# A low-rank decay product in two float32 passes, or as one bf16 matmul over six groups of rows

## The diff under test

The product becomes one bf16 matmul. z is held as its bf16 value (high) in rows 0 to 31 and again from row 96, as the bf16 value of the remainder (mid) in rows 32 to 63, and of what is left then (low) in rows 64 to 95. `wa2s` holds parts of the weights in groups of 16 rows, picked by the columns of `parts`: high in rows 0, 32 and 64, mid in rows 16 and 48, low in row 96. So the six groups pair (z, w) as high-high, high-mid, mid-high, mid-mid, low-high and high-low. The columns of `wz` are repeated so that the z matmuls write all groups at once. The bias leaves the product and enters ScalarE's exp as `bias=nba`. ScalarE copies z twice (bf16 and float32), GpSimd makes the parts of z in six operations a block, VectorE makes `wa2s` once a layer inside stage B, and z is made one step earlier (steps begin at -7).

```diff
         sgug_c = rc([128, 4], F32)
-        wa2a = rc([128, 512], F32)
-        e16 = rc([128, 1], F32)
+        wa2s = rc([128, 512], BF16)
+        parts = rc([128, 3], F32)
+        ba_c = rc([128, 4], F32)
+        nba = rc([128, 4], F32)
         modcs = [rc([128, 24, 2], F32) for _ in range(2)]
...
         ekr = [r([128, 512], F32) for _ in range(2)]
-        zlT = r([128, 512], F32)
+        zpt = [r([128, 512], BF16) for _ in range(2)]
         qtb = [r([128, 4, 512], BF16) for _ in range(2)]
...
         junkc = [r([128, 256], BF16) for _ in range(2)]
+        zf = r([128, 512], F32)
+        r = Region(arena, EX_O, ARENA_B)
+        wa2f = r([128, 512], F32)
+        wa2p = r([128, 512], BF16)
...
             turn["six"] = 0
-            for name in ("zl", "q", "k", "vc"):
+            for name in ("q", "k", "vc"):
                 pe.wait_ge(*at("w", l, name))
-            pe.wait_ge(*at("wa2", l))
-            for s in range(-6, NTILE + 1):
+            pe.wait_ge(*at("zlrep", l))
+            pe.wait_ge(*at("wa2s", l))
+            for s in range(-7, NTILE + 1):
                 t = s
...
                     bi, h, c0, Wd, tl = unit(u)
-                    pe.wait_ge(*at("C.z", l, bi))
+                    pe.wait_ge(*at("C.zs", l, bi))
                     b = fill(pe, "six", ("C.p", l, u), ("C.exp", l, u))
-                    pe.matmul(banks[b][:, 0:Wd], lhsT=wa2a[:, h * 128:(h + 1) * 128], rhs=zlT[:, 0:Wd], start=True,
+                    pe.matmul(banks[b][:, 0:Wd], lhsT=wa2s[:, h * 128:(h + 1) * 128], rhs=zpt[bi % 2][:, 0:Wd], start=True,
                               stop=True).then_inc(*ev("pe_C", "C.full.p", l, u))
-                if (s + 6) % 4 == 0 and (s + 6) // 4 < 5:
-                    bi = (s + 6) // 4
+                if (s + 7) % 4 == 0 and (s + 7) // 4 < 5:
+                    bi = (s + 7) // 4
                     c0, Wd, tl = BLOCKS[bi]
...
                     act.wait_ge(*at("O.store", 0, t))
-            for s in range(-6, NTILE + 1):
+            for s in range(-7, NTILE + 1):
                 t = s
...
                         act.wait_ge(*at("C.el", l, u - 3))
-                    act.activation(out=L, in_=banks[bank("C.p", l, u)][:, 0:Wd], func=AF.Exp, scale=-1.0).then_inc(
-                        *ev("act_C", "C.exp", l, u))
+                    act.activation(out=L, in_=banks[bank("C.p", l, u)][:, 0:Wd], func=AF.Exp, scale=-1.0,
+                                   bias=nba[:, h:h + 1]).then_inc(*ev("act_C", "C.exp", l, u))
                     act.wait_ge(*at("C.exp", l, u))
...
                             *ev("act_C", "C.v", l, s + 1, hf))
-                if (s + 6) % 4 == 0 and (s + 6) // 4 < 5:
-                    bi = (s + 6) // 4
+                if (s + 7) % 4 == 0 and (s + 7) // 4 < 5:
+                    bi = (s + 7) // 4
                     Wd = BLOCKS[bi][1]
                     act.wait_ge(*at("C.full.z", l, bi))
+                    if bi >= 2:
+                        act.wait_ge(*at("C.full.p", l, 4 * bi - 5))
+                    act.activation(out=zpt[bi % 2][:, 0:Wd], in_=banks[bank("C.z", l, bi)][:, 0:Wd],
+                                   func=AF.Copy).then_inc(*ev("act_C", "C.z", l, bi))
                     if bi >= 1:
-                        act.wait_ge(*at("C.full.p", l, 4 * bi - 1))
-                    act.activation(out=zlT[:, 0:Wd], in_=banks[bank("C.z", l, bi)][:, 0:Wd], func=AF.Identity,
-                                   bias=e16).then_inc(*ev("act_C", "C.z", l, bi))
+                        act.wait_ge(*at("C.zs", l, bi - 1))
+                    act.activation(out=zf[:, 0:Wd], in_=banks[bank("C.z", l, bi)][:, 0:Wd],
+                                   func=AF.Copy).then_inc(*ev("act_C", "C.z", l, bi))
                 if 0 <= s - 1 < NTILE:
...
+        def dve_wa2(dve, l):
+            dve.wait_ge(*at("wa2", l))
+            dve.wait_ge(*at("k.ident"))
+            if l == 1:
+                dve.wait_ge(*at("C.exp", 0, 19))
+                dve.wait_ge(*at("C.full.p", 0, 19))
+            dve.tensor_scalar(out=nba, in0=ba_c, scalar1=-1.0, scalar2=None, op0=ALU.mult, op1=ALU.bypass).then_inc(
+                *ev("dve_wa2", "nba", l))
+            dve.tensor_copy(out=wa2p, in_=wa2f).then_inc(*ev("dve_wa2", "wa2.h", l))
+            dve.wait_ge(*at("wa2.h", l))
+            dve.tensor_scalar(out=wa2s, in0=wa2p, scalar1=parts[:, 0:1], scalar2=None, op0=ALU.mult,
+                              op1=ALU.bypass).then_inc(*ev("dve_wa2", "wa2.sh", l))
+            dve.tensor_tensor(out=wa2f, in0=wa2f, in1=wa2p, op=ALU.subtract).then_inc(*ev("dve_wa2", "wa2.r1", l))
+            dve.wait_ge(*at("wa2.r1", l))
+            dve.tensor_copy(out=wa2p, in_=wa2f).then_inc(*ev("dve_wa2", "wa2.m", l))
+            dve.wait_ge(*at("wa2.m", l))
+            dve.scalar_tensor_tensor(out=wa2s, in0=wa2p, scalar=parts[:, 1:2], in1=wa2s, op0=ALU.mult,
+                                     op1=ALU.add).then_inc(*ev("dve_wa2", "wa2.sm", l))
+            dve.tensor_tensor(out=wa2f, in0=wa2f, in1=wa2p, op=ALU.subtract).then_inc(*ev("dve_wa2", "wa2.r2", l))
+            dve.wait_ge(*at("wa2.r2", l))
+            dve.scalar_tensor_tensor(out=wa2s, in0=wa2f, scalar=parts[:, 2:3], in1=wa2s, op0=ALU.mult,
+                                     op1=ALU.add).then_inc(*ev("dve_wa2", "wa2s", l))
...
                 n, R = len(tl), TILES[tl[-1]][1]
+                if it == 8:
+                    dve_wa2(dve, l)
                 dve.wait_ge(*at("B.full.s", l, it))
...
+        def pool_zlrep(pool, l):
+            pool.wait_ge(*at("w", l, "zl"))
+            wz = W[l, "zl"]
+            for c in (16, 32, 48, 64, 96):
+                pool.tensor_copy(out=wz[:, :, c:c + 16], in_=wz[:, :, 0:16]).then_inc(*ev("pool_C", "zlrep", l))
+        def pool_zsplit(pool, l, bi):
+            Wd = BLOCKS[bi][1]
+            z, zp = zf[:, 0:Wd], zpt[bi % 2][:, 0:Wd]
+            pool.wait_ge(*at("C.z", l, bi))
+            for i, p in enumerate((32, 64)):
+                pool.tensor_tensor(out=z[p:p + 32], in0=z[p:p + 32], in1=zp[p:p + 32], op=ALU.subtract).then_inc(
+                    *ev("pool_C", "C.zr1", l, bi, i))
+                pool.wait_ge(*at("C.zr1", l, bi, i))
+            for i, p in enumerate((32, 64)):
+                pool.tensor_copy(out=zp[p:p + 32], in_=z[p:p + 32]).then_inc(*ev("pool_C", "C.zm", l, bi, i))
+                pool.wait_ge(*at("C.zm", l, bi, i))
+            pool.tensor_tensor(out=z[64:96], in0=z[64:96], in1=zp[64:96], op=ALU.subtract).then_inc(
+                *ev("pool_C", "C.zr2", l, bi))
+            pool.wait_ge(*at("C.zr2", l, bi))
+            pool.tensor_copy(out=zp[64:96], in_=z[64:96]).then_inc(*ev("pool_C", "C.zs", l, bi))
+            pool.wait_ge(*at("C.zs", l, bi))
             pool.wait_ge(*at("B.sgu", l))
-            for s in range(-4, NTILE):
+            for s in range(-7, NTILE):
                 u, t = s + 4, s
...
                                            op0=ALU.mult).then_inc(*ev("pool_C", "C.S", l, t))
+                if (s + 7) % 4 == 0 and (s + 7) // 4 < 5:
+                    if 0 <= u < NU:
+                        pool.wait_ge(*at("C.el", l, u))
+                    if 0 <= t < 15:
+                        pool.wait_ge(*at("C.S", l, t))
+                    pool_zsplit(pool, l, (s + 7) // 4)
                 if t == 15:
...
             pool.memset(wflat(6 * K8, 2048), 0.0).then_inc(*ev("zeros", "zeros"))
-            pool.memset(wa2a, 0.0).then_inc(*ev("zeros", "zeros"))
             pool.memset(smask, 1.0).then_inc(*ev("zeros", "zeros"))
...
                 load_to(l, "k")
+                pool_zlrep(pool, l)
+                pool.memset(wa2f, 0.0).then_inc(*ev("pool_C", "wa2.zero", l))
                 load_to(l, ("gc", 1))
...
             sp.dma_start(out=glag_bc, in_=gla_g[l].partition_broadcast(128)).then_inc(*evd("small", "small", l))
-            if l == 0:
-                sp.wait_ge(*at("zeros"))
-            sp.dma_start(out=wa2a[0:16, :], in_=gla_wa2[l]).then_inc(*evd("wa2", "wa2", l))
-            sp.dma_start(out=wa2a[16:17, :], in_=gla_ba[l].rearrange("(o n) -> o n", o=1)).then_inc(*evd("wa2", "wa2", l))
+            sp.dma_start(out=ba_c, in_=gla_ba[l].rearrange("(g p) -> p g", p=128),
+                         allow_slow_non_contiguous=True).then_inc(*evd("small", "small", l))
+        def sp_wa2(sp, l):
+            sp.wait_ge(*at("wa2.zero", l))
+            for r in (0, 16, 32, 48, 64, 96):
+                sp.dma_start(out=wa2f[r:r + 16, :], in_=gla_wa2[l]).then_inc(*evd("wa2", "wa2", l))
...
                     sp.dma_start(out=o_pool[l, bi - 3], in_=orow[0:15, :]).then_inc(*evd("o_pool", "A.pool", l, bi))
+                sp_wa2(sp, l)
                 sp.wait_ge(*at("B.vg", l))
...
     masku = (j <= i).astype(np.float32)
-    e16 = np.zeros((128, 1), np.float32)
-    e16[16] = 1.0
+    parts = np.zeros((128, 3), np.float32)
```

(9 more changed lines are left out.)

## The computation

```python
z_lr = (h @ w_in)[..., 16 columns]                 # rank 16
log_a = log_sigmoid(z_lr @ wa2 + ba) / 16.0         # wa2 is 16 x 512, ba has 512 entries
# per head, with S the running state:
S_t = diag(exp(log_a_t)) S_(t-1) + k_t^T v_t ;  o_t = q_t S_t
y_c = rmsnorm(o) * silu(g_c)
```

## The kernel as it stood

| what | before |
|---|---|
| median of 3 runs (lowest to highest) | 1684.42 us (1682.89 to 1685.04) |
| the profiled execution's own time | 1685.27 us |
| span of its slowest core (all cores) | 1683.6 us (1676.7 to 1683.6) |
| granted TensorE clock of the cores, mean | 0.973 to 0.976 |
| TensorE busy | 1563.5 us, 93% |
| VectorE busy | 876.1 us, 52% |
| ScalarE busy | 695.3 us, 41% |
| GpSimd busy | 282.9 us, 17% |
| share of TensorE in the chain that ended last | 80% |

### Its profile

The page is one execution under the profiler, slowest core; times in us unless marked ns, Lnnn a source line. Parts: engine busy times, 40 slices in busy tenths (PEclk is TensorE's granted clock), DMA queues, the critical chain, the costliest instruction groups (busy, mean ns, idle before and its releaser), DMA issues.

```text
span 1683.6 us, 28810 instructions; the slowest of 8 cores (1676.7 to 1683.6 us)
## 1 busy us (share of the span) xinstructions
PE 1563.5 (93%) x9122; PEld 773.5 (46%) x9122; DVE 876.1 (52%) x1657; ACT 695.3 (41%) x1585; POOL 282.9 (17%) x339
## 2 busy tenths in 40 slices
PE   4788999999799999999977999999979999999996
PEld 1244444555444444444433444455544444444443
DVE  1266565666544344344797656556663344434455
ACT  5163615667532222222794352366663222222243
POOL 0010001334301101000441000023441001100045
PEclk9889999999899999999997999999999999999998
DMA  7944303000706375342974022300035204223065
GB/s 244 219 79 68 61 1 51 1 1 2 108 20 88 46 110 64 58 76 27 235 235 70 2 40 40 51 1 1 2 56 81 28 1 63 27 37 51 1 210 203
DMA packets 101910, 116.19 MB, mean 69 GB/s; under 512 B 8950, under 2 KB 89414, under 8 KB 100740
## 3 DMA queue, kind: packets, MB, share of 16 engines
q0 software_dynamic: 80368, 56.99, 25.2%
q1 hardware_dynamic: 21396, 57.37, 10.4%
HBM read 151.54 MB, written 19.78 MB: 102 GB/s over the span
## 4 chain that ended last, share of the span: by engine, by line
PE 80%; DVE 5%; issue 5%; ACT 5%; DMA 4%; SPq 1%; POOL 0%; DVEq 0%; ACTq 0%; POOLq 0%
PE bank L349 72%; DMA arena<-w_in 2%; PE bank L626 2%; DMA arena<-ada_w 1%; DVE arena L1193 1%; PE bank L603 1%; PE bank L605 1%; PE bank L611 1%; ACT arena L771 1%; PE bank L640 1%; PE bank L687 1%; ACT arena L831 1%; PE bank L413 0%; PE bank L509 0%; ACT arena L986 0%
## 5 line engine op out<-in xcount | busy, mean ns | idle before, releaser
L349 PE MATMUL bank<-arena 128*128 128x512 bf16 (+2 forms) x7456 | 1389.7, 345 | 16.8 <-DVE arena L1225 4.9
L349 PEld LDWEIGHTS bank<-arena 128*128 128x128 bf16 (+1 forms) x7456 | 634.8, 99 | 724.4 <-issue 53.3
L949 ACT ACTIVATE arena<-bank 128x512 f32<-128x512 f32 (+1 forms) x240 | 125.0, 522 | 445.8 <-PE bank L349 228.3
L1336 DVE TENSOR_TENSOR arena<-bank,arena 128x512 f32<-128x512 f32 (+1 forms) x240 | 142.6, 598 | 319.9 <-PE bank L349 314.2
L1449 POOL TENSOR_SCALAR arena<-arena 128x256 bf16<-128x256 f32 x120 | 108.6, 922 | 43.9 <-DVE arena L1295 43.9
L1504 POOL TENSOR_TENSOR arena<-arena 128x1024 f32<-128x1024 f32 (+1 forms) x34 | 79.9, 2350 | 154.5 <-DVE arena L1379 134.2
L1239 DVE TENSOR_TENSOR arena<-arena,bank 128x512 bf16<-128x512 bf16 (+1 forms) x80 | 45.9, 593 | 76.5 <-ACT bank L855 76.5
L1313 DVE SCALAR_TENSOR_TENSOR arena<-bank,arena 128x256 bf16<-128x256 f32 (+1 forms) x136 | 56.4, 477 | 29.3 <-ACT arena L910 27.6
L1424 POOL DMA_DIRECT2D arena<-w_in x22 | 19.4, 887 | 304.6 <-PE bank L349 138.5
L855 ACT ACTIVATE bank<-bank 128x512 f32<-128x512 f32 (+1 forms) x80 | 39.4, 508 | 70.2 <-PE bank L349 70.2
L1374 DVE SCALAR_TENSOR_TENSOR arena<-bank,arena 128x512 f32<-128x512 f32 (+1 forms) x68 | 47.7, 743 | 32.6 <-ACT arena L975 16.7
(11 more groups left out here) (142 smaller groups left out, 1286.3 us busy)
## 6 DMA issues: line engine op xcount, KB each, us to landing
arena<-w_in POOLq DMA_DIRECT2D x22, 1024.0 KB, 14.7
arena<-xin SPq DMA_DIRECT2D x32, 512.0 KB, 12.3
arena<-w_in POOLq DMA_DIRECT2D x24, 512.0 KB, 14.6
arena<-ada_w SPq DMA_DIRECT2D x8, 1024.0 KB, 14.1
arena<-ada_w POOLq DMA_DIRECT2D x8, 1024.0 KB, 14.5
x1s<-arena SPq DMA_DIRECT2D x16, 512.0 KB, 10.9
arena<-x1s SPq DMA_DIRECT2D x16, 512.0 KB, 6.7
y<-arena SPq DMA_DIRECT2D x16, 512.0 KB, 4.7
```

Of the source, the lines that this page charges most:

```text
L349: ins = pe.matmul(out, lhsT=lhs(k), rhs=rhs(k), start=(k == 0), stop=(k == n - 1))
L949: act.activation(out=gsg[i][:, 0:Wd], in_=banks[bank("M.g", l, dm, bi, i)][:, 0:Wd], func=AF.Sigmoid).then_inc(*ev("act_M", "M.sig", l, dm ...
L1336: dve.tensor_tensor(out=t_, in0=p, in1=gsg[i][:, 0:Wd], op=ALU.mult).then_inc(*ev("dve_M", "M.mul", l, dm, bi, i))
```

## Forecast, written ahead of the run

TensorE was taken to bound the attention stage's middle steps; -20.6 us for the product, +12.2 for the entry's idle time and +5 for the low clock gave -3.4 us. Expected 1681.5 us, between 1674 and 1690.

## Timing with the edit

Slower: a run takes 0.76% more time than it did.

The changed kernel takes 1696.51 us (median of 4 runs, 1695.9 to 1699.15) against 1684.33 us: a ratio of 1.0076, 95% interval 1.006 to 1.0092, so 12 us slower.

A forecast was written before the change was run, and what follows sets the result against it.

The forecast's parts named there:

- TensorE sets the time: Middle steps of the linear-attention stage: matmuls stand end to end, so the bf16 product saves 0.64 us a unit, 20.6 us.
- idle time up by 6.1 us a layer: Stage entry: first product waits for two copies and six GpSimd operations; TensorE idle grows from 1.0 to about 7 us.
- The low clock behind the gap: Stage entry, once a layer: the longer TensorE gap also lowers the granted clock, adding 2.5 us a layer.
- Later splits run beside long steps with GpSimd time to spare: Splits after the first: beside steps of over 10 us with some 6 us of GpSimd free; no cost of their own counted.
- The strongest other way: GpSimd operations nearer 2 us each, gap 13 us a layer, later splits delay state updates: about 1695 us; slower given 0.22.

The follow-up runs named there:

- the run whose entry kept a grant of 1.00: The changed kernel with the split of the first block of each layer alone left out, the other four blocks' splits kept: 1681.28 us, ratio 0.9966.

## Review

### Why the prediction was wrong

The prediction was 1681.5 us, slightly faster; the kernel took 1696.5 us, 12 us slower than before.

Three parts of the attention stage are told apart below, once for each of the two layers. The entry runs from the last product of the stage before to the first decay product. The first units are the time from there to the output of step 0, with five decay products in it. Then come the steps, one for each tile of 128 rows; a plain step is one without z matmuls.

**The main cause.** Two things make the outcome. First, the first decay product of each layer waits for a chain of two ScalarE copies and six GpSimd operations, and TensorE has nothing else to do meanwhile: the entry is 6.5 and 6.1 us longer in the two layers. Second, the cheaper product hardly shortens the steps, because a loop through ScalarE and VectorE takes 9.89 us a step where TensorE's own work took 9.97. The steps gained 1.0 and 0.0 us a layer.

**The step that failed: "TensorE sets the time", so 0.64 us for each of 32 units, 20.6 us.** The price was right: the product fell from 0.86 to 0.22 us. What failed is the reading that back-to-back matmuls leave room below them. They showed that TensorE was the longest in the step, not by how much. ScalarE was busy 68% of the time in these steps and VectorE 63%, which looked like slack, but their idle times in a step were waits for each other. With both operands merely turned to bf16 and nothing added, the kernel took 1672.9 us, 11 us faster and not 20.6: the first units gave 2.9 us a layer, the steps 1.0 and 4.0. With the changed kernel and one small VectorE instruction (the scaling of the sums of squares) issued ahead of the four state updates, plain steps fell from 9.89 to 9.33 us and the time from 1696.5 to 1683.6 us. The same move in the kernel before left its plain steps at 9.97 us. That pair shows the loop as the cap; the move was hardly a gain of its own (1.0 us in the two stages). In the changed kernel 6.8 us of the 20.6 arrived: 5.8 in the first units, by the run with the bf16 product alone, and 1.0 in the steps, where a later fall of the clock had taken 1.6. The 13.8 us that stayed out are nearly all of the 15 us by which the forecast missed; its other errors nearly cancel.

**The entry: idle time up by 6.1 us a layer.** Right: the entry grew by 6.5 and 6.1 us. The six GpSimd operations took 5.9 us where 5.7 was estimated; the estimate from 1024-column rows halved held, although the operations cover 32 partitions and not 128. With the parts of z left unmade for the first block alone, the entry was 4.3 and 4.8 us instead of 10.4 and 10.9, and the kernel took 1681.3 us.

**The low clock behind the gap: 2.5 us a layer.** The fall was there: a grant of 0.50, and sixteen matmuls in 5.05 us instead of 3.62. The Trainium skill, in "TensorE: Matmul & The Clock Gate", section "What's actually happening", tells of two states, 1.2 and 2.4 GHz, with the lower one the default that activity lifts; the trace agrees with its two levels. But it cost 1.0 and 0.8 us: the first transposes of step 0 began 23.3 and 23.0 us after the first product, and 22.2 us in the run whose entry kept a grant of 1.00. The term was sized more than twice too large. The clock also fell where nobody had looked. In that other run it fell to 0.54 after a wait of 2.00 us at step 0, and cost 1.7 us a layer. In the changed kernel it fell to 0.50 near the end of the second layer's steps, after a wait of 1.42 us, and cost 1.6 us; this is why these steps gained nothing while the first layer's gained 1.0. At the same place of the first layer a wait of 1.33 us took no clock, so the length of the wait alone does not foretell it here.

**Later splits run beside long steps with GpSimd time to spare.** Right for the middle steps: without any split the plain steps stayed at 9.89 us. Wrong for the second block's split, which falls among the short steps ahead of the first tile: with it the transposes of step 0 began 1.0 us later than without any split (22.2 against 21.2 us). The VectorE scan took 2.18 us beside the split instead of 1.22. The Trainium skill, in "SBUF — State Buffer", section "Who interferes with whom", says that a VectorE instruction with two SBUF inputs contends with a GpSimd instruction that reads SBUF; the scan has two SBUF inputs, and the trace agrees, with 0.96 us for one meeting.

**The strongest other way** named the slower side with two parts, GpSimd operations of 2 us each and late state updates, for about 1695 us. The time fits by luck, the mechanism does not: the operations of the entry took 0.6 to 1.2 us, and it was the saving that stayed out.

**The sum, put right, for both stages:** entry +12.6 us, first units -0.4, steps -1.0, which is +11.2 us in the mean of the cores. The -0.4 of the first units is made of -5.8 for the bf16 product, +2.0 for the second block's split, +1.8 for the low clock, and some +1.5 that the changed kernel takes even without any split; which of its other edits costs this was not tested. The other stages were 1.7 us shorter in that mean, and the slowest core of the profiled runs came out 10.8 us longer. The medians differ by 12.2 us; what of that lies beyond the 11.2 us of the two stages was not traced.

### What to carry to other kernels

Before counting a saving on the busiest engine, add up one period of each loop that the other engines close among themselves, waits included: the distance to the next longest loop is what can be won, here some 0.1 us a step of 0.64. Shortening the second loop (here by issuing a small instruction ahead of 1.65 us of state updates) pays next to nothing until then; afterwards it pays until TensorE's own work is the longest again, here 0.56 us a step. And preparation that moved off the critical engine still has a first time, where nothing runs ahead of it: price that one by the whole dependent chain. And when a run is used to price a low clock, read the granted clock over the whole stretch that is compared, for the fall may have moved to another place.

### What the runs showed of the hardware

GpSimd's operations on 32 partitions cost as much per column as on 128: 1.15 us for a 32x512 subtraction, against 2.35 us for a 128x1024 addition, both float32.

ScalarE's exp with its bias in a tile took 697 ns in the median where the exp without one took 591 ns (lines of the exp, minimum/median/maximum in ns, before and then after):

```profile
L874 ACT ACTIVATE arena<-bank x40: 218/591/619, 264.9 to 1244.3; 128x512 f32<-128x512 f32 x32, 128x64 f32<-128x64 f32 x8
```

```profile
L882 ACT ACTIVATE arena<-bank,arena x40: 318/697/722, 268.2 to 1254.7; 128x512 f32<-128x512 f32 x32, 128x64 f32<-128x64 f32 x8
```

The Trainium skill, in "ScalarE: Activation LUTs", section "What ACT_TABLE_LOAD costs", gives some 93 ns for each pointer operand; the trace has 106 ns, which is near it. The exp is a member of the loop: the loop went round in 9.81 us with the bias inside the bf16 product, and in 9.89 us with the bias inside the exp, with the splits and without them.
